# Products that nobody reads, between the scores, the outputs and the states of a chunked recurrence

**Profile.** One profiled execution on the slowest core, in us unless ns is written; L12 is line 12 of the kernel. 1 busy time (PEld: TensorE's weight loads), 2 busy tenths in 40 slices (PEclk: granted clock), 3 DMA queues, 4 the chain that ended last, 5 costly groups with the idle time before them and its releaser, 6 DMA issues.

```text
span 2101.7 us, 27446 instructions
## 1 busy us (share of the span) xinstructions
PE 1935.5 (92%) x10190; PEld 1622.9 (77%) x10190; DVE 1554.0 (74%) x1585; ACT 1255.0 (60%) x1290; POOL 10.5 (1%) x8
## 2 busy tenths in 40 slices
PE   7548789999968999999879999999999999999997
PEld 7437689977848998976658888888888888888886
DVE  6673568846556654564389898998988989898997
ACT  5753456545634443551257777776777777777775
POOL 0000000000000000000010000000000000000000
PEclk9865899999979999995789999999999999999999
DMA  8210235554313555441139999899998989999895
GB/s 352 100 64 17 101 128 187 186 182 140 121 40 123 184 186 189 154 153 55 41 132 366 353 339 371 326 361 345 351 363 332 367 323 366 350 339 368 327 364 198
DMA packets 68041, 490.83 MB, mean 234 GB/s; under 512 B 7681, under 2 KB 7937, under 8 KB 8577
## 3 DMA queue, kind: packets, MB, share of 16 engines
q1 hardware_dynamic: 67824, 489.31, 62.2%
q0 software_dynamic: 144, 0.52, 0.1%
HBM read 488.75 MB, written 1.05 MB: 233 GB/s over the span
## 4 chain that ended last, share of the span: by engine, by line
PE 86%; DVE 8%; ACT 4%; issue 1%; DMA 0%; SPq 0%; ACTq 0%; DVEq 0%
PE ps L401 24%; PE ps L403 19%; PE ps L410 19%; PE ps L412 5%; PE ps L405 5%; PE ps L421 2%; DVE wl L1547 1%; PE ps L639 1%; PE ps L965 1%; PE ps L640 1%; PE ps L641 1%; PE ps L805 1%; PE ps L824 1%; ACT wh L1042 1%; PE ps L877 1%
## 5 line engine op out<-in xcount | busy, mean ns | idle before, releaser
L2270 DVE TENSOR_TENSOR wl<-raw,wh 128x2048 fp32r<-128x2048 f32 x336 | 763.2, 2289 | 81.3 <-ACT wh L1473 81.1
L1473 ACT ACTIVATE wh<-raw 128x2048 fp32r<-128x2048 f32 x336 | 642.5, 1917 | 196.3 <-PE ps L410 195.9
L401 PE MATMUL ps<-wh,work_r 128*128 128x512 f32 (+1 forms) x1532 | 609.2, 398 | 6.6 <-DVE work_r L1752 2.6
L403 PE MATMUL ps<-wh,work_r 128*128 128x512 f32 (+1 forms) x1532 | 608.3, 397 | 0.0
L410 PE MATMUL ps<-wl,work_r 128*128 128x512 f32 (+1 forms) x1532 | 445.6, 395 | 0.0
L1547 DVE TENSOR_TENSOR wl<-raw,wh 128x2048 fp32r<-128x2048 f32 x125 | 285.9, 2291 | 187.1 <-ACT wh L1042 186.9
L401 PEld LDWEIGHTS ps<-wh,work_r 128*128 128x128 f32 x1532 | 288.7, 188 | 72.4 <-issue 5.5
L410 PEld LDWEIGHTS ps<-wl,work_r 128*128 128x128 f32 x1532 | 288.2, 188 | 69.4
L403 PEld LDWEIGHTS ps<-wh,work_r 128*128 128x128 f32 x1532 | 288.7, 188 | 68.4
L1042 ACT ACTIVATE wh<-raw 128x2048 fp32r<-128x2048 f32 x125 | 238.4, 1911 | 126.2 <-PE ps L410 117.4
L401 PE MATMUL ps<-hTh,wh 128*128 128x256 f32 x896 | 222.7, 286 | 1.1 <-DVE hTl L1579 1.0
(11 more groups left out here) (372 smaller groups left out, 1774.6 us busy)
## 6 DMA issues: line engine op xcount, KB each, us to landing
raw<-in_units SPq DMA_DIRECT2D x461, 1024.0 KB, 6.6
x<-in_x SPq DMA_DIRECT2D x1, 1024.0 KB, 5.1
work<-in_lru_w SPq DMA_DIRECT2D x1, 1024.0 KB, 15.4
xn<-in_mem SPq DMA_DIRECT2D x1, 1024.0 KB, 16.4
out<-x SPq DMA_DIRECT2D x2, 512.0 KB, 3.4
consts<-in_consts SPq DMA_DIRECT2D x1, 768.0 KB, 18.5
work<-in_moe_gain POOLq DMA_DIRECT2D x1, 512.0 KB, 4.1
consts<-in_consts SPq DMA_DIRECT2D x1, 488.0 KB, 5.7
```

What stands on the lines that cost most here:

```text
L401: nc.tensor.matmul(out, sh, mh, start=(first and j == 0), stop=False)
L403: nc.tensor.matmul(out, sl, mh, start=False, stop=False)
L1473: A(wh[:, n % SPLIT, :], raw[:, n % RAW, :], ACT.Copy).then_inc(sem("hi_made"), 1)
L2270: V.tensor_tensor(wl[:, n % SPLIT, :], raw[:, n % RAW, :], wh[:, n % SPLIT, :].bitcast(F32), ALU.subtract).then_inc(sem("lo_made"), 1)
```

**Starting point.**

| | us |
|---|---|
| median of three runs | 2108.89 |
| lowest and highest run | 2102.62, 2111.59 |
| profiled execution, its own time | 2103.55 |
| its span, first to last instruction | 2101.7 |
| TensorE busy (share of the span) | 1935.5 (92%) |
| VectorE busy | 1554.0 (74%) |
| ScalarE busy | 1255.0 (60%) |
| mean granted clock of TensorE over the span | 0.934 |

**Task.**

```python
def chunk_gated_recurrence(q, k, v, log_f):
    ...
    C = HGRN_CHUNK
    ...
    b = jnp.cumsum(lf, axis=-2)
    b_last = b[..., -1:, :]
    b_mid = b[..., C // 2:C // 2 + 1, :]
    scores = jnp.einsum('nbhtk,nbhsk->nbhts', q * jnp.exp(b - b_mid), k * jnp.exp(b_mid - b))
    causal = jnp.tril(jnp.ones((C, C), dtype=bool))
    o_intra = jnp.einsum('nbhts,nbhsv->nbhtv', jnp.where(causal, scores, 0.0), v)
    q_inter = q * jnp.exp(b)
    k_state = k * jnp.exp(b_last - b)
    chunk_decay = jnp.exp(b_last[..., 0, :])

    def step(state, xs):
        qi, ks, vc, dec = xs
        o = jnp.einsum('bhtk,bhkv->bhtv', qi, state)
        state = dec[..., None] * state + jnp.einsum('bhsk,bhsv->bhkv', ks, vc)
        return state, o
```

**Change tried.** A helper inside TensorE's stream issues n products of 128x128 weights with 512 columns, both operands from the f32r tile `hTl`, into PSUM bank 1, with no semaphore. It is called with 3 behind each head's scores in both halves, and with 1 behind the output of each head in each chunk.

```diff
--- before.py
+++ after.py
@@ -790,6 +790,11 @@
         for j in range(4):
             pe.wait_ge(*reached("hgrn_in_read", 2 * j + 2))
             token_major("hgrn_in2", UNITS_AT["hgrn_w_in"] + 8 + 2 * j, hTh, hTl, (2 * j, 2 * j + 1))
+        def keep_busy(n):
+
+            for _ in range(n):
+                nc.tensor.matmul(ps[:, 1, :], hTl[:, 0, 0:P], hTl[:, 0:2, :], start=True, stop=True)
+
         for half in range(2):
 
             pe.wait_ge(*reached("hgrn_in_read", 16))
@@ -804,7 +809,10 @@
                         col0 = h * P + (c // 2) * 64 + lo
                         ins = nc.tensor.matmul(ps[q0:q0 + m, 0, col0:col0 + 32], gK[:, h, c * 64:c * 64 + m],
                                                gQ[:, h, c * 64 + lo:c * 64 + lo + 32], start=True, stop=True)
+                if h < 3:
+                    keep_busy(3)
             counted(ins, "hgrn_scores")
+            keep_busy(3)
             pe.wait_ge(*reached("hgrn_factors", 4 * half + 4))
             for h in range(4):
                 for t in range(TT):
@@ -827,6 +835,7 @@
                         ins = nc.tensor.matmul(o, gq[:, head, c * 64:(c + 1) * 64], state[:, h, :], start=False,
                                                stop=True)
                     counted(ins, "hgrn_o")
+                    keep_busy(1)
                 if c < 3:
                     for h in range(4):
                         head = 4 * half + h
```

**After the run.** New time over old: 1.0153, so slower.

| | before | changed |
|---|---|---|
| median, us | 2110.24 (4 runs, 2102.62 to 2111.71) | 2135.22 (4 runs, 2129.27 to 2143.14) |
| profiled execution, its own time, us | 2103.55 | 2134.44 |
| its span, us | 2101.7 | 2132.7 |
| TensorE busy in the span, us | 1935.5 | 1968.0 |
| mean granted clock | 0.934 | 0.931 |

The ratio is 1.0153, 95% interval 1.0101 to 1.0204: the change makes the kernel slower. The recurrence's ends are read from the chain of waits. It is 34.2 us longer; behind it the changed execution took 0.8 us more, and ahead of it it happened to be 4.1 us earlier, which makes the 31.0 us between the two spans. The medians are only 25.0 us apart. One execution of each kernel was profiled, so how long the recurrence was in the others is not known.

The account below looks back on a forecast made before the run. The prediction took TensorE to bound the touched stretch. With a risen clock, 12.5 us of added products + 5 us of deductions - 31.4 us saved = -14 us, so 2095 us, range 2086 to 2134.

Parts of the forecast that it names:

- What bounds the stretch: Recurrence, 944 to 1016 us: TensorE bounds it, busy for 68.59 of 72 us at granted clock 0.50.
- I lean to a rise: Scores and outputs of the recurrence: the added f32r products lift the clock from 0.50 to 1.00; called close to even.
- a mixed stretch elsewhere in the kernel: Between 597 and 603 us: f32 and f32r products, f32r somewhat over half the time, went from low to high clock.
- The price of a product: Each of 56 added products: 0.43 us at the low clock, 0.22 us at the high; 24 or 12.5 us in all.
- the rival that the prediction named: Mixture too thin, above all in later chunks: clock stays 0.50, products cost 24 us, 2131 us; slower by over 0.5%: 0.40.
- The gain at a high clock: Recurrence's f32 work: at the f32 pairs' ratio of 0.54, 68.59 us fall to 37.2, saving 31.4 us.
- 31.4 - 12.5 = 18.9 us: Recurrence at the high clock: 31.4 us saved on f32 work, against 12.5 us for the 56 added products.
- about 2 us for a low start: Start of the recurrence: the first products still run at the low clock, about 2 us lost.
- about 3 us for the second half's factors: Second half: factors come from ScalarE and VectorE at their own pace and will be waited for, about 3 us, an estimate.

**Why the prediction was wrong.**

**The main cause.** The 56 idle products stood in TensorE's order, in a stretch that TensorE bounds, and ran almost all of the time at the low clock. At its prices, three in a row took 1.58 us and one alone 0.73 us: 8 x 1.58 for the scores, 24 x 0.73 for the outputs of the later chunks, and 8 x 0.85 for the first chunk, where the pair of f32 instructions beside it also slowed from 0.49 to 0.61 us. That is 37 us; the recurrence grew by 34.2 us (71.0 to 105.2). Of the rest, 0.7 us is the last product, which stands behind the last output and holds nobody up, 0.4 us came back at the key transposes, whose first weight load ran under the product before, and some 1.7 us was won while the clock was high. The other 55 all stand on the chain of work that ended last. Without the 32 products behind the outputs, the recurrence took 81.2 us and the kernel was 0.6% over the kernel before (interval 0.25% to 0.96%) instead of 1.5%. The lengths of the recurrence are from one profiled execution each; the medians of the kernels before and changed are 25.0 us apart.

**What bounds the stretch** was read rightly: TensorE. Before the change it was busy for 68.59 of 72 us, and every product that was added but the last lengthened it; none was hidden in a wait.

**"I lean to a rise"** is the step that failed. The prediction took a mixed stretch elsewhere in the kernel, where somewhat over half of the time was f32r products and the clock went from 0.50 to 1.00, as a sign that a thinner mixture would also rise; it called this close to even. Here the granted clock rose once, behind the first half's last scores and key transposes, and fell about 3 us later, in the first chunk's outputs; the mean over the recurrence was 0.52. With the start made high by a burst of 24 products, it lasted through the scores and fell at the same place. With three products instead of one behind each output, f32r products had a little over half of the time, as in the stretch that served as the sign; still it stayed at 0.50 for the whole first half, and held 1.00 through most of the second half's chunks. So the share of f32r products alone does not settle the clock. What else does is open. In the profiles with three products of 512 columns behind each head's scores, nine halves ran their scores at the low clock (but for some 0.4 us at the start of two); in five of them the clock rose behind the last scores and key transposes. Without these products, or with 128 columns, it rose there in none of five. Four of the five rises were lost again in the first chunk's outputs, behind the wait of 1.2 us for ScalarE; no run took that wait away.

The page *TensorE: Matmul & The Clock Gate* of the Trainium skill (Why this matters for your kernels) advises to keep TensorE continuously busy for the high clock. This trace does not bear that out for such products: at 1012 to 1046 us TensorE was busy for 34.00 of 34.00 us at 0.50.

**The price of a product** was mis-sized at both clocks. The prediction took 0.43 us at the low and 0.22 us at the high clock, from f32r products in a stream of their own kind. Between f32 products a weight load of 0.29 us lay open before each group at the low clock: a group of four took 2.01 us, and a single product of 128 columns still 0.41 us. At the high clock a single one took 0.43 us and three took 0.90. So even the rival that the prediction named, the clock staying low, was priced too cheap: 24 us against the 34.2 us of the profiled recurrence. That its 2131 us for the kernel lies near the measured 2135.22 us does not bear out its sum.

**The gain at a high clock** was over-rated too. The prediction scaled all the f32 work by 0.54. Where the clock was high, a head's scores took 1.64 us instead of 2.40 (0.68) and an output pair 0.36 instead of 0.62 (0.58). An estimate from these rows for a recurrence at the high clock throughout, with no further wait: scores 8 x (1.64 + 0.90), transposes 2 x 1.0, waits 2 x 1.2, first chunks 8 x 0.79, state products 6 x 1.08, later outputs 24 x (0.72 + 0.43), together 65 us. That is 6 us less than the 71.0 us of before, where the prediction had 31.4 - 12.5 = 18.9 us ahead of its two deductions: by this estimate the change had some 6 us to win and 34 us to lose. The deductions themselves, about 2 us for a low start and about 3 us for the second half's factors, cannot be read from any run: in none did the clock stay high through the first half.

**What to carry to other kernels.**

Idle products that are meant to lift TensorE's clock are paid in full when TensorE is what bounds the stretch, so price them at the low clock, between the products that they will really stand among, and ask first what the high clock would win net of them. Here one alone cost 0.73 us where its stream price was 0.43 us; standing together they share one open weight load. A wait is the cheaper place: 24 of them in a wait of 4.3 us took 5.4 us and neither cost nor gained anything that could be measured (ratio 1.0003, interval 0.9966 to 1.0040, which is 7 us down to 8 us up). The recurrence behind them was only 2.4 us shorter, as its f32 products lost the high clock within 5 us.

**What the runs showed of the hardware.**

- Full occupation did not bring the high clock. TensorE was busy for 48.00 of 48.00 us at 0.50 with three f32r products behind each f32 output, and the same products ran for 21.5 us at 1.00 in the second half of the same execution.
- The high clock can be lost under full load: f32 scores alone fell to 0.50 about 5 us after a burst of f32r products, with no idle time; with three f32r products behind each head the clock stayed at 1.00 through the scores.
- An f32r product on the whole array that stands between f32 products on a half or a quarter of it has an open weight load, which is hidden inside a stream of f32r products: 0.29 us at the low clock, 0.21 us at the high one (0.43 us for a single product against 0.22). The change of type alone does not open one: f32 transposes on the whole array, right behind f32r products, had their first load 0.43 us ahead of them, under the product before. f32 pairs with 64x64 weights took 0.49 us among themselves and 0.61 us between products with 128x64 weights. That it is the part of the array is what these rows suggest; no run varied it alone.
